# When the column sums of diagonal attention blocks are folded: five blocks later, in block order

**Profiler page.** How to read it: one execution, slowest core, us unless ns; L and a number is a source line. 1 busy time by engine, 2 the same in 40 slices (tenths; PEclk the granted TensorE clock), 3 DMA queues, 4 the chain that set the end, 5 groups by cost and what they waited for, 6 DMA issues and landing times.

```text
span 1292.5 us, 23760 instructions; the slowest of 8 cores (1287.0 to 1292.5 us)
## 1 busy us (share of the span) xinstructions
PE 1196.9 (93%) x7812; PEld 498.5 (39%) x7812; DVE 724.7 (56%) x1195; ACT 825.0 (64%) x984; POOL 121.8 (9%) x201
## 2 busy tenths in 40 slices
PE   2899999999999999999999999899899799999997
PEld 1444446332334333334333344333234244444443
DVE  2449875664766676566567657656621332232266
ACT  3627772888988888888889888888854022122132
POOL 2300010010000101000000000000012011100022
PEclk9999999998999999999999999999899899999999
DMA  9756659413221423131322042114039435461634
GB/s 230 159 89 102 98 96 192 74 31 76 57 57 50 77 70 56 51 75 41 66 69 62 22 101 57 41 50 93 15 104 243 45 34 58 38 84 17 221 140 162
DMA packets 134822, 110.05 MB, mean 85 GB/s; under 512 B 85936, under 2 KB 115248, under 8 KB 134704
## 3 DMA queue, kind: packets, MB, share of 16 engines
q1 hardware_dynamic: 69920, 84.04, 22.1%
q0 software_dynamic: 64784, 24.48, 18.5%
HBM read 103.94 MB, written 28.44 MB: 102 GB/s over the span
## 4 chain that ended last, share of the span: by engine, by line
PE 71%; ACT 13%; issue 8%; DVE 4%; DMA 3%; POOL 1%; ACTq 0%; DVEq 0%; SPq 0%; POOLq 0%
PE ps L839 10%; PE ps L975 9%; PE ps L858 9%; PE ps L657 6%; PE ps L707 6%; PE ps L967 4%; PE ps L990 4%; PE ps L909 4%; ACT spt L1129 4%; ACT wtb L1129 4%; PE ps L960 4%; PE ps L703 3%; PE ps L940 3%; PE ps L671 3%; PE ps L880 2%
## 5 line engine op out<-in xcount | busy, mean ns | idle before, releaser
L1129 ACT ACTIVATE wtb<-ps 128x1024 bf16<-128x1024 f32 (+2 forms) x320 | 273.3, 894 | 69.5 <-PE ps L839 58.5
L1129 ACT ACTIVATE spt<-ps 128x1024 bf16<-128x1024 f32 (+2 forms) x320 | 278.3, 895 | 36.3 <-PE ps L839 27.0
L839 PE MATMUL ps<-qT,kT 64*128 64x512 bf16 (+3 forms) x1280 | 215.0, 354 | 20.8 <-ACT spt L1129 10.8
L858 PE MATMUL ps<-spt,cb 128*128 128x512 bf16 (+3 forms) x640 | 175.7, 357 | 5.0 <-ACT wtb L1129 4.4
L1156 ACT ACTIVATE gs<-ps,bgate 128x512 f32<-128x512 f32 x64 | 43.9, 687 | 185.1 <-PE ps L975 185.1
L707 PE MATMUL ps<-hT,wst 128*128 128x512 bf16 x512 | 149.0, 383 | 0.0
L1496 DVE TENSOR_TENSOR tt<-ps,gs 128x512 f32<-128x512 f32 x64 | 44.2, 692 | 176.8 <-ACT gs L1156 176.8
L839 PEld LDWEIGHTS ps<-qT,kT 64*128 64x128 bf16 x1280 | 62.2, 93 | 193.9 <-issue 185.6
L975 PE MATMUL ps<-hT,wst 128*128 128x512 bf16 x512 | 117.9, 384 | 0.0
L909 PE MATMUL ps<-wtb,vtok 128*64 128x512 bf16 (+3 forms) x640 | 90.3, 360 | 1.5 <-DVE vtok L1213 0.9
L1254 DVE SCALAR_TENSOR_TENSOR acc<-xraw,convw,acc 128x2048 f32<-128x2048 f32 x36 | 84.6, 2349 | 5.0 <-ACT acc L1032 2.5
(11 more groups left out here) (146 smaller groups left out, 1454.7 us busy)
## 6 DMA issues: line engine op xcount, KB each, us to landing
seg<-cs_rows SPq DMA_DIRECT2D x32, 512.0 KB, 4.6
wst<-w_in POOLq DMA_DIRECT2D x32, 256.0 KB, 6.4
wst<-w_in POOLq DMA_DIRECT2D x5, 1024.0 KB, 14.7
region<-x SPq DMA_DIRECT2D x8, 512.0 KB, 13.8
xmore<-x SPq DMA_DIRECT2D x8, 512.0 KB, 14.7
sz_rows<-zst SPq DMA_DIRECT2D x32, 128.0 KB, 4.9
xs_rows<-xst SPq DMA_DIRECT2D x16, 256.0 KB, 3.2
xsc<-xs_rows SPq DMA_DIRECT2D x16, 256.0 KB, 2.9
```

Source lines behind the costliest of these rows:

```text
L839: ins = e.matmul(ps[b0 + a_][:, q0:512], lhsT=kT[par][pr, c * 128:(c + 1) * 128], rhs=qT[par][pr, Q * 512 + q0:(Q + 1) * 512], start=opens ...
L858: ins = e.matmul(ps[b0 + a_][:, q0:512], lhsT=CB(CI_NEGGE), rhs=sap[:, a_, :], start=opens, stop=not opens, skip_group_check=True)
L1129: e.activation(out=dst, in_=psall[:, b0:b0 + 2, q0:512], func=fn).then_inc(*weighed.up(n))
```

**Timings so far.**

- time, median of 3: 1290.52 us (1289.75 to 1292.28)
- profiled execution: 1294.02 us, span of the slowest core 1292.5 us
- TensorE (PE) busy: 1196.9 us, 93% of the span
- ScalarE (ACT) busy: 825.0 us, 64%
- VectorE (DVE) busy: 724.7 us, 56%
- chain of waits that ended last: PE 71%, ACT 13%, issue 8%, DVE 4%

**Computes.**

```
for blk in range(L // 128):
    logits = q[blk] @ k[:kend].T * scale
    mask = ki < qi
    log_fail = where(mask, log_sigmoid(-logits), 0)
    between = cumsum(log_fail, reverse=True) - log_fail      # sums over later keys
    w = where(mask, exp(log_sigmoid(logits) + between), 0)
    out[blk] = w @ v[:kend]
```

**Patch.** A block of phase 0 becomes ready for its fold by its distance from the current block: off the diagonal two blocks later, as before; on the diagonal five blocks later instead of three. The list of ready blocks now ends at the first block that is not ready, so that blocks are folded strictly in their order. Nothing else differs; the room that a step gives to background projections (`room`) is computed from the folds in it, as before.

```diff
+import itertools
+
 import numpy as np
...
     def folds(seq, n, atleast):
 
-        ready = [T for T in unfolded if T["n"] <= n - (3 if T["i"] >= 0 else 2)]
+        ready = list(itertools.takewhile(lambda T: T["n"] <= n - (5 if T["i"] >= 0 else 2), unfolded))
         if len(ready) < atleast and not any(T["closes"] for T in ready):
             return
         for T in ready:
             unfolded.remove(T)
             seq.append(T)
```

**Outcome.** Run time stayed within half a per cent, down by 0.47%.

The changed kernel takes 1286.36 us (median) where the kernel before takes 1291.8 us (median of its runs beside it): the ratio is 0.9953, 95% interval [0.9941, 0.9965], or 6.1 us less by the ratio. The profiled execution took 1287.24 us, with a span of 1285.7 us on the slowest core.

The account below looks back on a forecast made before the run. Compute was taken to bound the attention passes, TensorE handing logits to ScalarE one block ahead. Mask waits of 8.7 us minus 2.4 us for delayed weights: 6 us gained, 1284.5 us predicted, range 1279 to 1290.5.

Parts of the forecast that it names:

- mask waits of 8.7 us: Attention part, whole run: folds wait 8.7 us in 18 places for VectorE's masks, nearly all on TensorE's path; these waits go.
- 2.4 us given back: Weighing phase, eight head pairs: second-block weights delayed behind eight folds, about 0.3 us in each, 2.4 us lost.
- The first fold burst of every pass loses its mask waits too: Every pass: first fold burst moves two blocks later, grows from five to seven, and its mask waits go; no separate size.
- the burst after it: Every pass, the fold burst following the first one: claimed to shrink by two or three folds.
- the way to the other side: Seven-fold bursts starve ScalarE in 16 passes, eight folds outlast the table load: about 10 us lost against 8.7 won, 1292 us.
- Most of the moved folds' 0.75 us lies beside ScalarE's table load of 1.28 us: First weighing step, second pass: five moved folds (16 matmuls) cost 0.75 us, mostly beside the 1.28 us table load.
- Projections pulled forward are work moved, not removed: Room freed by the moved folds is filled with background projections pulled forward; counted as no gain of its own.

**Why the prediction was right.**

The main cause of the 6.1 us (ratio 0.9953) is that TensorE no longer stalls on late masks in one place: the burst of five folds (16 small matmuls that add up the sums of five blocks) that stood in front of the last block's logits in the second pass of every head pair. Folds of diagonal blocks wait for a mask that VectorE applies. With the mask wait of these folds taken away and nothing moved, the kernel took 0.9925 of the time before, 9.7 us less. With the distance of five given to the second query group of each pass alone, it took 0.9953, all that the change gives; given to the first group alone, 1.0002, nothing. Below, phase 0 of a pass computes logits and their softplus, phase 1 the weights; times over seven head pairs are those of core 0.

- *The forecast of about 6 us gained, as mask waits of 8.7 us less 2.4 us given back.* Net right, and in part by luck. The mask waits fell from 8.7 to 0.7 us. But both terms came out larger: taking the waits of that one burst away was worth 9.7 us, and the new place of the folds gave 3.6 us of it back (9.7 less 6.1). The two errors, 1.0 and 1.2 us, nearly cancel. The length of the attention part says the same: 722.3 us before, 712.7 us with the waits taken away, 716.5 us after the change (medians of the eight cores).
- *Why the first term is larger than the wait that the profile books.* On core 0 only 7.2 us of idle time before these folds was put down to masks. The pass read closely shows what a stall cost: 1.89 us from the first of the five folds to the next logits with the waits (560.02 to 561.91 us), 0.61 us without, a difference of 1.28 us where the two waits sum to 0.91 us. ScalarE's gap behind it, 1.18 us, goes entirely; on core 0 these gaps sum to 9.1 us over the eight pairs (0.85 to 1.36 us each), close to the 9.7 us measured.
- *The first fold burst of every pass loses its mask waits too.* Wrong: it had none. Of the 18 waits on core 0, 14 lay in the second group of the second pass and 4 in the first weighing step of the first pass. The row gave a sum and a count for the whole run, and the prediction spread them over all passes without asking where they lay. Nor does the burst after it always shrink: in the first pass it goes from three blocks to one, in the second it keeps four, two steps later, and the third goes from three to one.
- *Seven folds in one burst could starve ScalarE (the way to the other side).* They cost nothing in the change: moving the first bursts alone gave 1.0002 [0.9993, 1.0011]. There the room for projections (matmuls for later heads that fill up a step) shrinks with the folds in a step. Where that room was left as before, so that the seven folds met a step with projections, the first pass's phase 0 grew from 139.1 to 141.4 us over seven pairs, and the kernel took 0.9991.
- *Most of the moved folds' 0.75 us lies beside ScalarE's table load of 1.28 us, about 0.3 us per pair is given back.* Too small. Phase 1 of the second pass became 3.7 us longer over seven pairs, 0.53 us each. In the pass shown, the burst of 28 matmuls ends about with the load, but the sums of the phase's second block stand behind it: they start 1.36 us after the start of the load (562.00 to 563.36 us) where it was 0.78 us (563.47 to 564.25 us). The third weights begin 3.60 us after the start of the load (562.00 to 565.60 us); with the waits taken away and the folds in place it was 3.01 us. Nearly the whole 0.61 us of the moved folds shows.
- *Projections pulled forward are work moved, not removed.* Right, as far as the attention part goes: with only the five folds moved and every projection left in its old step, it took 716.6 us on core 7, as after the change (716.6 us). The projections shift time between phases: with the second groups alone moved, phase 0 of the second pass took 148.1 us and phase 1 of the first 170.5 us over seven pairs; with every projection left in its old step besides, 146.2 and 172.7 us. By which waits was not traced.

Taking the five folds out of phase 0 saved nothing there beyond their waits. Over seven pairs phase 0 of the second pass took 155.0 us before, 146.3 us with the waits taken away and the folds in place, and 146.2 us with the folds moved and the projections as before. Once the waits are gone, ScalarE runs that phase's last seven softplus without a gap, and 0.6 us less of TensorE work in it finds no use.

The masks were late because VectorE reached them late: in the pass shown they began at 560.34 and 561.14 us, each behind a piece of the state-space branch of 1.22 and 0.69 us, though their inputs had been ready at 557.11 and 558.19 us. The Trainium skill, page "PSUM — Partial Sum Buffer", section "Engine vs sequencer instructions", says that VectorE's queue is strictly first in, first out; this trace agrees, with VectorE running from 556.47 to 562.63 us without a gap and the masks in their places between the pieces. That issuing the masks ahead of those pieces would do as much was not tried.

**What to carry to other kernels.**

Before pricing a wait by its sum over the run, find out where its instances lie: all that this change gained came from one burst per head pair. The idle time booked at a stalled instruction can be less than what the stall costs: here 7.2 us were booked and 9.7 us were won by ending the waits, and the gaps that the stall left on ScalarE (9.1 us over eight pairs) were the better price. Such a gap is no price by itself, though. With the first groups alone moved, ScalarE's gaps behind the first fold burst of the second pass grew from 7.5 to 11.1 us over the eight pairs, and phase 0 of that pass, 154.7 us over seven pairs, was no longer than before (155.0 us). To see whether moving an instruction or ending its wait is what helps, end the wait in place: here that was 3.6 us better than the move.

**What was not expected of the hardware.**

A stalled burst of small matmuls costs more than its waits. Sixteen fold matmuls in one flow took 0.61 us, 38 ns each, although a single one lasts 0.27 us in the records; broken by two waits of 0.91 us in sum they took 1.89 us. The 0.37 us that is left over fits a burst that has to start again after each wait; as the ends of matmuls in the records are modelled, the split between wait and restart is an estimate. The Trainium skill, page "TensorE: Matmul & The Clock Gate", section "Step-by-step: what each phase is for", describes how the drain of a matmul overlaps the fill of the next, so that one alone costs more than one in a stream; the two bursts agree with that in direction, and no run here tells the drain from other costs of a restart.
